# Filler matmuls on constants removed from a two-block diffusion kernel

## The edit

All calls of `keep_warm` go, and the function with them: six matmuls behind the transposes of each of the last eight steps of the neighbourhood attention, four before a joined pair of units that isn't split by tokens, eight before the norm statistics at the transition to the second block, and six before the head sums of the second `sgv` unit in each layer of the second block.

```diff
     def na_trans(n):
         tr[n] = add("trans", na=True, eb=n % 2, col=n % 2 * P, nk=len(NA_CHUNKS[n % 4]), qt=n % 4)
         tr[n].after = [soft[n - 1]]
-        tr[n].idle = n >= n_steps - 8
...
-            def keep_warm(n, turn=None):
-
-
-                if turn is not None:
-                    wait_steps([step_of_turn[turn - 2].reader])
-                    dst = PS[:, turn % 2, 0:256]
-                else:
-                    if last_scores[1] is not None:
-                        wait_steps([last_scores[1].reader])
-                    dst = SP_[:, 1, 0:256]
-                for _ in range(n):
-                    pe.matmul(dst, ONES[:], CS[:], start=True, stop=True)
-
...
                 if s.split:
                     pair_by_parts(s, v)
                     return
-                if v:
-                    keep_warm(4)
...
                 elif s.kind == "nstat":
-                    if s.tok is None and s.g != 0:
-                        keep_warm(8)
                     if s.tok is None:
                         pe.wait_ge(dve_done, s.d0)
...
                 elif s.kind == "hnorm":
-                    if s.what == "sgv" and s.m:
-                        keep_warm(6)
                     wait_steps(s.after)
...
                     ins.then_inc(score_mm[1] if s.na else turn_mm, 1)
-                    if s.idle:
-                        keep_warm(6, s.idle)
```

## The computation

```python
def first_block(x, ctx, ...):
    for i in range(4):                       # pool, NA, conv, pool
        hx = _rmsnorm(x, norm_g[i]) * (1 + scale) + shift
        yx = mixer_i(hx, ...)                # matmuls with 1024 x 1024 blocks
        x = x + gate * yx
    return _rmsnorm(x, final_g)

def _na_mixer(h, hc, w_in, rpb, w_out, ...): # 16 heads of 64, 8 x 64 grid
    q, k, v, g = split(h @ w_in, 4)
    logits = concat([q @ k_window + bias, q @ k_ctx])
    p = softmax(logits)
    o = p_loc @ v_window + p_ctx @ v_ctx
    return (o * silu(g)) @ w_out

def chunk_spatial_gate(u, v, v_g, w_s, b_s): # second block
    vh = rms_norm(gelu(v) by heads, v_g)     # sums of squares by head
    return gelu(u) * (w_s @ vh + b_s)
```

## Baseline

| What | Before |
|---|---|
| Time, median of 3 runs | 2811.57 us (2810.99 to 2812.51) |
| Profiled execution, its own time | 2812.67 us |
| Its span in the trace | 2810.9 us |
| Mean granted TensorE clock | 0.969 |
| TensorE (PE) busy | 2669.6 us, 95% |
| VectorE (DVE) busy | 1694.2 us, 60% |
| ScalarE (ACT) busy | 954.0 us, 34% |
| GpSimd (POOL) busy | 156.0 us, 6% |

### Its profile

How to read it: one execution, slowest core, us unless ns; L and a number is a source line. 1 busy time by engine, 2 the same in 40 slices (tenths; PEclk the granted TensorE clock), 3 DMA queues, 4 the chain that set the end, 5 groups by cost and what they waited for, 6 DMA issues and landing times. The chain is left out here.

```text
span 2810.9 us, 36408 instructions
## 1 busy us (share of the span) xinstructions
PE 2669.6 (95%) x14118; PEld 2231.7 (79%) x14118; DVE 1694.2 (60%) x2669; ACT 954.0 (34%) x1478; POOL 156.0 (6%) x84
## 2 busy tenths in 40 slices
PE   7999899999999989889899899999998999999999
PEld 3888688888877887778687788888887777878887
DVE  3887666666577988864565764544335456544343
ACT  2222444444232233333453321212223345333222
POOL 0000000000000000000262000000000036000000
PEclk9999899999999999999899999999999989999999
DMA  6243334433355635411101243334221210133322
GB/s 225 90 150 120 126 129 140 146 131 124 108 176 176 201 106 165 142 44 54 52 1 53 86 139 120 125 121 130 68 68 59 61 45 1 61 91 96 97 91 98
DMA packets 88540, 296.32 MB, mean 105 GB/s; under 512 B 10288, under 2 KB 13360, under 8 KB 87856
## 3 DMA queue, kind: packets, MB, share of 16 engines
q1 hardware_dynamic: 88368, 293.98, 32.2%
HBM read 291.85 MB, written 2.10 MB: 105 GB/s over the span
## 5 line engine op out<-in xcount | busy, mean ns | idle before, releaser
L878 PE MATMUL turns<-h_hi,w_hi 128*128 128x512 f32 (+1 forms) x2552 | 826.4, 367 | 53.1 <-DVE h_lo L1445 32.0
L878 PE MATMUL turns<-h_hi,w_lo 128*128 128x512 f32 (+1 forms) x2552 | 809.2, 360 | 0.0
L878 PE MATMUL turns<-h_lo,w_hi 128*128 128x512 f32 (+1 forms) x2552 | 805.2, 358 | 0.0
L878 PEld LDWEIGHTS turns<-h_hi,w_hi 128*128 128x128 f32 x2552 | 444.8, 193 | 143.7 <-DVE h_lo L1445 45.9
L1215 ACT ACTIVATE w_hi<-w_raw 128x1024 fp32r<-128x1024 f32 x300 | 316.4, 1055 | 544.4 <-PE turns L878 505.9
L878 PEld LDWEIGHTS turns<-h_hi,w_lo 128*128 128x128 f32 x2552 | 442.6, 192 | 70.7
L878 PEld LDWEIGHTS turns<-h_lo,w_hi 128*128 128x128 f32 x2552 | 442.6, 192 | 70.5 <-issue 1.0
L1442 DVE TENSOR_TENSOR w_lo<-w_raw,w_hi 128x1024 fp32r<-128x1024 f32 x300 | 366.6, 1222 | 103.3 <-ACT w_hi L1215 102.7
L828 POOL TENSOR_SCALAR tmp<-tmp,softmax_stats 128x768 f32<-128x768 f32 (+1 forms) x80 | 155.9, 1951 | 2231.7 <-DVE softmax_stats L1686 2231.4
L1445 DVE SCALAR_TENSOR_TENSOR x_lat<-turns,modulation,x_lat 128x512 f32<-128x512 f32 (+1 forms) x121 | 86.1, 711 | 309.2 <-PE turns L878 307.3
L878 PE MATMUL turns<-m_hi,w_lo 128*128 128x512 f32 (+1 forms) x768 | 237.2, 358 | 0.0
(11 more groups left out here) (238 smaller groups left out, 3217.5 us busy)
## 6 DMA issues: line engine op xcount, KB each, us to landing
w_raw<-in_wpack SPq DMA_DIRECT2D x300, 512.0 KB, 3.6
ada_raw<-in_adapack SPq DMA_DIRECT2D x176, 512.0 KB, 4.2
bias<-in_bias SPq DMA_DIRECT2D x64, 320.0 KB, 3.2
ada_first_a<-in_adapack SPq DMA_DIRECT2D x12, 512.0 KB, 8.7
x_lat<-in_xT SPq DMA_DIRECT2D x1, 2048.0 KB, 8.6
x_ctx<-in_ctxT SPq DMA_DIRECT2D x2, 1024.0 KB, 8.7
ada_first_b<-in_adapack SPq DMA_DIRECT2D x4, 512.0 KB, 14.7
cond_rows<-in_crow SPq DMA_DIRECT2D x4, 512.0 KB, 10.3
```

Of the source, the lines that this page charges most:

```text
L878: ins = pe.matmul(dst[:, lo:lo + sz], w, x[:, lo:lo + sz], start=first and n == 0, stop=last and n == 2)
```

## Timing with the edit

The kernel needs nearly the same time, 0.26% more.

The kernel became slower. Without the filler it takes 2819.86 us (median of 6 runs, 2816.44 to 2823.38); the kernel before took 2812.04 us beside it (6 runs, 2810.86 to 2814.16). The ratio is 1.0026, with a 95% interval from 1.0013 to 1.0038, which is 7.3 us of 2812, between 3.7 and 10.7 us.

What follows compares the result with a forecast made beforehand. The prediction took TensorE, filler included, to bound the kernel nearly everywhere. It summed 9 us gained in the last attention pair, plus 1 us elsewhere, minus 3 us for the lower clock, to 7 us less: 2805 us, range 2797 to 2813.

Steps and rivals of the forecast that it cites:

- What bounds the tail before: Last attention pair: TensorE, filler included, is on the path; VectorE waited 1.69 us for it before the next scores.
- The chain without filler: Last attention pair: steps of 3.0 and 4.4 us, 3.7 in the mean; 10.7 us gained in eight steps at 2.4 GHz.
- The clock in the tail: Last attention pair: with part of the tail at 1.2 GHz, the gain is 9 us in place of 10.7.
- The other places: Filler outside the last pair: removal gives perhaps 1 us back; a lower clock at four such places may cost 3 us.
- The way to be slower that the prediction named: Most of the tail at 1.2 GHz, first units after each transition at half speed: about 2818 us; chance of slower 0.09.

## Looking back

### Why the prediction was wrong

**What was said, and the main cause.** The forecast was 7 us faster, and the kernel became 7.8 us slower by the medians, 7.3 by the ratio. The main cause is the clock in the last pair of the neighbourhood attention. The tail is the stretch there from VectorE's first read of scores to the first matmul of the update behind the attention. Without filler TensorE waits between its short pieces of work, the granted clock alternates between its two levels, and its mean over the tail falls from 1.00 to 0.65. The tail takes 42.8 in place of 39.0 us. With the filler of this place alone removed the kernel took 2816.5 us beside 2811.8 (ratio 1.0016, 1.0007 to 1.0026), and its tail 42.4 us at the same 0.65. With three filler matmuls in place of six the clock stayed at 1.00 and the tail took 36.4 us. So the fall of the clock costs about 6.5 us (42.8 less 36.4), and the filler that no longer blocks gives 2.6 us back (39.0 less 36.4). The tail carries some 4.5 of the 7.3 us; the other places carry the rest, and how they do it is open.

**What bounds the tail before: right for half of the steps.** The forecast said that TensorE, filler included, set the pace there, and that VectorE waited for it for 1.69 us in a step; it counted a gain in each of eight steps. With three filler matmuls this wait is gone from the steps without a product by v: they take 3.11, 2.46 and 2.77 us from read to read in place of 3.34, 4.03 and 4.18. The steps with a product gain nothing: 6.00, 6.09 and 6.28 us in place of 6.00, 5.87 and 6.05.

**The chain without filler: one of its two steps was mis-sized.** The forecast estimated 3.0 us for a step without a product by v and 4.4 us for one with it, 3.7 in the mean, and so a gain of 10.7 us in eight steps at the full clock. Measured at the full clock, with three filler matmuls, they took 2.8 and 6.1 us in the mean. The first estimate held; the second was 1.7 us short. The product by v (1.83 us) stands in front of the transposes, ScalarE can't make the next exponentials before it has copied these, and VectorE can't go on before it has the exponentials. I had counted the product as if it ran beside that chain. The three filler matmuls that are left don't explain it: in the step of 6.09 us the transposes behind them wait for VectorE for another 0.29 us. Of 10.7 us the tail gave 2.6, even at the full clock.

**The clock in the tail: the step that turned the sign.** The forecast named the risk and gave the whole of it less than 2 us (9 in place of 10.7). The measured price was 6.5 us. Two things were missed. A slower TensorE isn't hidden by the gaps, since the work done at 1.2 GHz includes each of the four products by v behind the first fall, and everything waits on them: 3.25 us against 1.83 us, by which I estimate 5.7 of the 6.5 us. And the pattern repeats: at the full clock the work is over early (busy for 1.80, 2.02 and 0.91 of 3.40 us in three such stretches), a wait follows, and the next product by v meets the lower clock. In all the tail was forecast 9 us shorter and came out 3.9 us longer. Of these 12.9 us, 8.1 are the chain's (10.7 less 2.6) and 4.8 the clock's (6.5 less 1.7); with the clock at 1.00 it would still have been shorter.

**The other places: right in sign and roughly in size, not in the reason.** The forecast counted 3 us of loss and 1 us of gain for the transition, the joined pairs and the head sums. With these fillers alone removed the kernel was slower by 2.8 us (ratio 1.0010, 1.0002 to 1.0019). The reason given, slower tiles behind the transition, isn't what the traces show: with the filler at the transition and before joined pairs alone removed, the clock was at 0.50 for 20.5 in place of 13.6 us there, and VectorE went from an instruction at the start of that stretch to one behind it in 51.7 us, against 51.8 before. The kernel then took 2813.5 us beside 2810.7 (ratio 1.0005, 0.9996 to 1.0014), and with the filler before the head sums alone removed 2812.0 us beside 2810.7 (ratio 1.0006, 0.9997 to 1.0015); both intervals hold 1, and neither rules out the whole 2.8 us. Where these 2.8 us arise stays open. A part may come from stretches of 1.2 GHz in code that the change doesn't touch; that was not shown as an effect of the change.

**The way to be slower that the prediction named was half the one that came.** It was described as gaps that drop the clock for most of the tail, with slower units behind each transition, at 2818 us, with a chance of 0.09; the first half of it is what the traces show, and the time was 2819.9 us. That the two times lie so near is in part luck, since the second half isn't shown. Its mechanism was in the text, but it was priced as an exception.

### What to carry to other kernels

Before filler is removed from an engine whose clock depends on its work, work out its busy share without it, and price the pieces on the chain at the lower clock as well as at the higher one; here TensorE was busy for 29.0 of the 42.8 us of the tail without filler, and the clock fell. Filler can be too long and too short: six matmuls a step blocked the scores, three held the clock and made the tail 2.6 us shorter (a gain that the time of the whole kernel, 2811.0 us beside 2811.8, doesn't resolve), two let the clock fall once in each pair of steps. Work that stands in front of the transposes in program order belongs to the chain, however much slack its engine shows on average.

### What the runs showed of the hardware that wasn't expected

Short waits were enough to lower the granted clock. In the changed kernel it fell at 705.8 us after a stretch in which TensorE had been busy for 1.80 of 3.40 us, and at 692.2 us after one of 3.75 of 6.20 us. The longest waits of TensorE in these two stretches were 1.59 and 2.45 us. The Trainium skill's page "TensorE: Matmul & The Clock Gate", section "HAM oscillation — how this bites in real kernels", describes a kernel that falls back to the lower clock in each wait for a transfer and begins every tile cold; this trace agrees in kind (four falls in 47 us), with waits for VectorE of at most 2.49 us in place of the page's waits for a transfer of about 3 to 5 us.

Code that is the same in two kernels can meet the lower clock in one and not in the other. This is the same eight microseconds of the convolution layer's first units, some 70 us behind the tail and without any filler in either kernel: with three filler matmuls in the tail, then in the changed kernel (windows).

```profile
799.00:807.00 8.00, 6.08 (x27) 4.72 (x26) 7.75 (x13) 1.06 (x1) 0.00 (x0) 1.00 0.70 209
```

```profile
804.00:812.00 8.00, 6.06 (x20) 4.55 (x19) 7.89 (x13) 1.06 (x1) 0.00 (x0) 0.79 0.82 286
```

TensorE gets through 27 matmuls in the one and 20 in the other. The missing filler of the tail isn't needed for this: a kernel with all six filler matmuls in the tail, without those of the other places, had a clock of 0.79 in this stretch too, and the kernel before had 1.00. In this way the part behind the tail took between 2077.5 us (two filler matmuls) and 2082.3 us (the kernel before) in traces of kernels that are identical from there on; single traces can't place a difference of 2 or 3 us, and the runs of one kernel spread over some 10 us (2806.95 to 2816.74 us for 35 runs of the kernel before).
